# A decoder layer on eight cores: whole first loads, own weight pieces among the key states, distances copied on chip

**Trace summary.** One profiled execution on the slowest core, in us unless ns is written; L12 is line 12 of the kernel. 1 busy time (PEld: TensorE's weight loads), 2 busy tenths in 40 slices (PEclk: granted clock), 3 DMA queues, 4 the chain that ended last, 5 costly groups with the idle time before them and its releaser, 6 DMA issues.

```text
span 861.4 us, 10592 instructions; the slowest of 8 cores (850.1 to 861.4 us)
## 1 busy us (share of the span) xinstructions
PE 730.9 (85%) x3729; PEld 366.1 (43%) x3729; DVE 194.3 (23%) x525; ACT 131.4 (15%) x222; POOL 89.2 (10%) x102
## 2 busy tenths in 40 slices
PE   5999999999999999999996997689767776665665
PEld 4655456644559646844442432233222222121111
DVE  3542201256745477300214000000000000000001
ACT  5631101111111113312101100001000000000010
POOL 0048406603200020000002000000000000000000
PEclk9888888888888999999997999999999999999999
DMA  8979998698789999999999999999999999999995
GB/s 221 334 253 316 295 271 302 232 313 230 243 270 323 337 354 334 339 341 347 329 342 337 348 334 342 342 344 337 345 334 344 340 341 338 342 341 337 342 341 171
DMA packets 44116, 271.94 MB, mean 316 GB/s; under 512 B 5793, under 2 KB 9377, under 8 KB 12193
## 3 DMA queue, kind: packets, MB, share of 16 engines
q1 hardware_dynamic: 43490, 268.65, 93.4%
q10 hardware_dynamic: 576, 2.62, 0.8%
HBM read 268.63 MB, written 2.62 MB: 315 GB/s over the span
## 4 chain that ended last, share of the span: by engine, by line
PE 54%; SPq 27%; DMA 12%; DVE 3%; issue 2%; ACT 1%; DVEq 0%; ACTq 0%
SPq L605 27%; PE ps L712 25%; DMA raw<-w 11%; PE ps L663 6%; PE ps L650 5%; PE ps L788 4%; PE ps L703 2%; PE ps L746 2%; PE ps L730 1%; PE ps L708 1%; PE ps L807 1%; PE ps L817 1%; PE ps L762 1%; DMA raw<-x_t 1%; PE ps L640 1%
## 5 line engine op out<-in xcount | busy, mean ns | idle before, releaser
L712 PE MATMUL ps<-raw,h_st 128*64 128x512 f32 x704 | 171.0, 613 | 60.4 <-DMA raw<-w 54.5
L712 PE MATMUL ps<-raw,f_st 128*64 128x512 f32 x352 | 87.1, 611 | 46.2 <-DMA raw<-w 46.2
L712 PEld LDWEIGHTS ps<-raw,h_st 128*64 128x64 f32 x704 | 50.6, 139 | 163.0 <-issue 162.3
L712 PE MATMUL ps<-raw,h_dil 128*64 128x512 f32 x416 | 116.5, 698 | 0.0
L712 PEld LDWEIGHTS ps<-raw,f_st 128*64 128x64 f32 x352 | 26.2, 138 | 106.4 <-issue 106.2
L788 PEld LDWEIGHTS ps<-fold,ev 128*128 128x128 f32 x408 | 52.3, 199 | 38.5 <-issue 38.0
L788 PE MATMUL ps<-fold,ev 128*128 128x64 f32 x408 | 58.6, 288 | 2.2 <-ACT ev L1002 2.2
L1296 DVE TENSOR_TENSOR f_st<-ps,act_t 128x256 f32<-128x256 f32 x11 | 4.7, 425 | 240.4 <-PE ps L788 240.4
L712 PEld LDWEIGHTS ps<-raw,h_dil 128*64 128x64 f32 x416 | 30.5, 153 | 60.6 <-issue 60.2
L663 PE MATMUL ps<-a_both,heavy_high 128*128 128x512 f32 x128 | 46.3, 447 | 0.0
L1002 ACT ACTIVATE ev<-ps,rstd 128x512 f32<-128x512 f32 x22 | 15.1, 687 | 177.5 <-PE ps L712 176.1
(11 more groups left out here) (220 smaller groups left out, 711.2 us busy)
## 6 DMA issues: line engine op xcount, KB each, us to landing
raw<-w SPq DMA_DIRECT2D x234, 1024.0 KB, 32.3
raw<-wh SPq DMA_DIRECT2D x7, 1024.0 KB, 10.4
raw<-x_tok SPq DMA_DIRECT2D x4, 1024.0 KB, 11.9
raw<-x_t SPq DMA_DIRECT2D x3, 1024.0 KB, 13.3
raw<-w SPq DMA_DIRECT2D x8, 256.0 KB, 21.6
raw<-wh SPq DMA_DIRECT2D x4, 256.0 KB, 8.1
raw<-x_t SPq DMA_DIRECT2D x4, 256.0 KB, 7.7
u_d<-u_st ACTq DMA_DIRECT2D x1, 1024.0 KB, 10.9
```

What stands on the lines that cost most here:

```text
L712: mm = nc.tensor.matmul(o[rows, :], own(4 * j + k), w[:, k, :], start=first and k < 2, stop=last and k >= 2)
```

**Old kernel.**

| what | value |
|---|---|
| time, median of 2 runs | 855.99 us (855.53 to 856.45) |
| the profiled execution | 862.94 us, span 861.4 us on its slowest core |
| spans of the eight cores | 850.1 to 861.4 us |
| TensorE busy | 730.9 us (85%) |
| VectorE, ScalarE, GpSimd busy | 194.3, 131.4, 89.2 us |
| moved by DMA | 271.94 MB, 316 GB/s over the span |
| chain that ended last | TensorE 54%, SyncE's queue 27%, DMA 12% |

**Computes.**

```python
h = rms_norm(x, norm_mix_pre)
q, k, v, u, gate_a, gate_s = jnp.split(h @ w_in, IN_SPLITS, axis=-1)
# 12 heads in three groups of (window, dilation): (128, 1), (512, 4), (2048, 16)
attn = softmax_mix(dilated_window_attention(q, k, v, slopes, window, dilation))
attn_branch = attn @ w_attn_up
y = jax.nn.gelu(s5_ssm(u, ...))                 # diagonal state space over positions
ssm_branch = (y @ w_glu_v) * jax.nn.sigmoid(y @ w_glu_g)
merged = jax.nn.sigmoid(gate_a) * attn_branch + jax.nn.sigmoid(gate_s) * ssm_branch
x = x + rms_norm(merged @ w_out, norm_mix_post)
h = rms_norm(x, norm_ffn_pre)
f = (jax.nn.silu(h @ w_ffn_gate) * (h @ w_ffn_up)) @ w_ffn_down
return x + rms_norm(f, norm_ffn_post)
```

**Modification.** The first heavy piece and the first block of x are loaded like the others, in one load of 1 MB each, and the loads of the three small parameters stand behind them. In the stream of pieces the first key piece goes ahead of the last two own pieces of chunk 11; these are now computed behind the first and the second key state, and the first own piece of chunk 12 between the last two score units. The last heavy group has seven own pieces instead of nine. The distances are stored for one head and loaded into 32 partitions, and GpSimd copies them to the other three blocks of 32 partitions.

```diff
@@ def stream():
     order = [("own", n, j) for n in range(C_KEYS) for j in range(4)]
-    order += [("key", j) for j in range(4)]
+    order[-2:-2] = [("key", 0)]
+    order += [("key", j) for j in range(1, 4)]
     order += [("own", n, j) for n in range(C_KEYS, C_VO) for j in range(4)]
...
-M_KEY, M_TOKEN, M_GLU = M["key", 0], M["token", 0], M["own", C_GLU, 0]
+M_KEY, M_K1, M_TOKEN, M_GLU = M["key", 0], M["own", C_K1, 0], M["token", 0], M["own", C_GLU, 0]
...
-OWN_IN_GROUP = (0, 2, 3, 7, 8, 9, 10, 9)
+OWN_IN_GROUP = (0, 2, 3, 7, 8, 9, 10, 7)
@@ def unit_order():
-    order += [("g", 0, 0), ("g", 0, 1)]
+    order += [("g", 0, 0), ("p", M_KEY + 1), ("g", 0, 1), ("p", M_KEY + 2)]
     for i in range(8):
         order += [("s", i // 2, i % 2)] + ([("g", (i + 2) // 2, i % 2)] if i < 6 else [])
-    order += own_units(M_KEY + 4, M_TOKEN - M_KEY - 4)
+    order[-1:-1] = [("p", M_K1)]
+    order += own_units(M_K1 + 1, M_TOKEN - M_K1 - 1)
...
-SOFTMAX = AT["p", M_KEY + 10]
+SOFTMAX = AT["p", M_K1 + 6]
...
-            (AT["p", 38], 0), (AT["g", 2, 1], AT["g", 3, 1]), (AT["s", 3, 0], AT["p", M_KEY + 4]))
+            (AT["p", 38], 0), (AT["g", 2, 1], AT["g", 3, 1]), (AT["s", 3, 0], AT["p", M_K1]))
...
-U_LOAD_AT = (19, 37, M_KEY + 5)
+U_LOAD_AT = (19, 37, M_K1 + 1)
...
-TILEWISE = (("h", 0), ("x", 0), ("p", PIECES - 2), ("p", PIECES - 1))
+TILEWISE = (("p", PIECES - 2), ("p", PIECES - 1))
@@ SyncE
-            for k in range(4):
-                load_tile(LOADS[0], k)
-                load_tile(LOADS[1], k)
-            parameters()
-            for load in LOADS[2:]:
+            for load in LOADS:
+                if load == ("x", 1):
+                    parameters()
...
-                if load == ("p", M_KEY + 3):
+                if load == ("p", M["key", 3]):
                     sp.wait_ge(heavy_done, 4 * HEAVY - 4)
-                    sp.dma_start(dist[:], A["dist"]).then_inc(late_in, 16)
+                    sp.dma_start(dist[0:32, :], A["dist"]).then_inc(late_in, 16)
@@ VectorE, softmax_max
-                    dve.wait_ge(late_in, 16)
+                    dve.wait_ge(dist_spread, 3)
@@ GpSimd, after the tables
+            pool.wait_ge(late_in, 16)
+            for head in range(1, HEADS):
+                nc.gpsimd.tensor_copy(dist[32 * head:32 * head + 32, :], dist[0:32, :]).then_inc(dist_spread, 1)
+                pool.wait_ge(dist_spread, head)
@@ def distances(core):
-    return np.tile(np.concatenate(out, axis=1).astype(np.float32), (HEADS, 1))
+    return np.concatenate(out, axis=1).astype(np.float32)
```

More of the change, by code:

```diff
@@ L293, in loads_into @@
     if kind == "h":
-        return i // 2 + (i % 2)
-    heavies = sum(1 for h in range(1, HEAVY) if OWN_RAW + h % 2 == slot_of(load))
+        return i // 2 + 1
+    heavies = sum(1 for h in range(HEAVY) if OWN_RAW + h % 2 == slot_of(load))
     return heavies + sum(1 for x in LOADS[:LOADS.index(load) + 1]
@@ L489, in build @@
         f_made = sem("f_made")
+        dist_spread = sem("dist_spread")
         row_in, turned_x2, kept_x2 = sem("row_in"), sem("turned_x2"), sem("kept_x2")
@@ L718, in key_states @@
                 if i == 0:
-                    pe.wait_ge(*arrived(("p", M_KEY + j)))
+                    pe.wait_ge(*arrived(("p", M["key", j])))
                 if j == i == 0:
@@ L725, in key_states @@
                     pe.wait_ge(g_low, 2 * j + i - 1)
-                w = raw[slot_of(("p", M_KEY + j))][:, :].rearrange("p (h n) -> p h n", n=512)
+                w = raw[slot_of(("p", M["key", j]))][:, :].rearrange("p (h n) -> p h n", n=512)
                 for a in range(2):
```

**Estimate beforehand.** TensorE was taken to bound the kernel to 247 us, the DMA engines from 262 us. Start +2.2, key stage -1.5 and distances -0.6 summed to +0.1, about 856; predicted 856.0 us, range 853.0 to 859.0.

**Effect.** The edit cost 0.58% of the run time.

The changed kernel takes 859.05 us (median of 11 runs, 857.82 to 860.82) beside 855.06 us of the kernel before (10 runs): ratio 1.0058, 95% interval 1.0041 to 1.0074. The medians are 4.0 us apart, just above the range that was given. Times are medians, and ratios are of the fast runs alone, as in some executions one die runs longer at a lower clock, so the two can differ a little.

A forecast was written before the change was run, and what follows sets the result against it.

The forecast's parts named there:

- the end is the moment of DMA saturation plus fixed bytes: Whole kernel: from 262 us the DMA share stays 1 at about 340 GB/s, so moving the saturation moment moves the end.
- the start costs 2.2 us: Kernel start: TensorE waits for the whole 2 MB instead of first quarters, so it starts likeliest 2.2 us later.
- the forecast's 1.5 to 3.3 us: Kernel start: the range given for how much later TensorE starts, with 2.2 us likeliest.
- the whole lag is passed on: Up to 247 us: TensorE has no gap, so its late start counts in full, +2.2 us.
- the key stage gives back 1.5 us: Key stage: two own pieces move behind the first key state, so first scores and waiting loads come sooner, -1.5 us.
- the short distance load gives 0.6 us: Distance load: 512 KB become 128 KB, 1.1 us at 340 GB/s, counted as -0.6 because DMA engines had 14% idle.
- the copies cost nothing: Distances: the three GpSimd copies end well before softmax and add no time.
- forecast's own slower case: First blocks land at 13 us, the 4 us lag passes on whole, the key stage returns nothing: 860 us; no chance given.

**Why the forecast of no change was wrong.**

The main cause of the 4 us (855.06 to 859.05 us, ratio 1.0058) is the late start of TensorE: with the first heavy piece (the first 1 MB of the weights used for all tokens) and the first x block in one load each, it starts 3.9 us later, and since it bounds the kernel up to about 225 us, the weight loads that wait for the slots it frees are late as well. Two things show it. By 225 us, before the first key state, cores 0 to 5 had already moved 1.3 MB less (62.8 instead of 64.1 MB in the mean), which is 3.9 us at the 340 GB/s of the later stages. And with more matmuls put into the heavy stage of the kernel before, so that TensorE bounds it at the full clock too, the whole first loads alone took the time from 856.4 to 862.3 us (ratios to the kernel before 1.0251 and 1.0327), while the new key order and the short distance load, with the quarters kept, left it where it was within the noise (1.0253).

- **That the end is the moment of DMA saturation plus fixed bytes: right.** From 262 us on both kernels move 339 GB/s at a share of 1.00 on core 0. The time went before that: on core 0 the mean of the first 262 us fell from 287 to 280 GB/s, 1.8 MB; less the 0.4 MB that the change saves, this is 4.2 us of loading.
- **That the start costs 2.2 us: the mechanism was right, the size was not.** TensorE began at 12.8 us instead of 8.9 in the mean of the eight cores, so the term was 3.9 us. Some 0.5 us of the shortfall is the starting point: 9.39 us was read on the slowest core, whose first matmul was the latest of the eight. The rest is the second megabyte, for which the forecast took 10 to 12 us, as if fewer issues and longer packets were a gain in time to the first use; on core 3 it was in at 12.39 us. They did move more, 206 GB/s instead of 130 in the first ten microseconds on core 0. But both whole loads have to be in before the first matmul, and the four loads behind them, now issued from 5 us on instead of 10, share the DMA engines: of the 2.57 MB that core 3 had moved by 12.39 us, about 0.4 MB were theirs, which is 1.2 us at the 321 GB/s of that stretch (an estimate). The Trainium skill ("DMA: Bandwidth & Descriptors", section "Rules for kernel authors") asks for 1 MiB or more per load for the most bandwidth; the trace agrees as to bandwidth, and shows that the first loads of this kernel are paid in latency. The low end of the forecast's 1.5 to 3.3 us should also have read 1.3 (10 + 0.7 - 9.39).
- **That the whole lag is passed on: nearly right in the measured runs, and only under its condition.** On cores 0 to 5 the second heavy piece began 3.2 us later in the median (24.2 to 27.4 us) and the eighth still 3.5 us later (209.2 to 212.7): little was made good in 185 us. On a chip that granted the full clock the same whole loads, alone in the kernel before, did not move the time of the slowest core clear of noise (ratios 1.0003 and 1.0008), though they lengthened the mean span of the eight cores by 2.7 and 1.8 us; there the DMA engines were at a share of 0.99 to 1.00 between 60 and 100 us, where in the changed kernel at the clock of 0.81 it was 0.85 to 0.90.
- **That the key stage gives back 1.5 us: wrong, nothing of it was seen.** The scores did come sooner: counted from the start of the eighth heavy piece, the first began 2.3 us sooner in the mean of cores 0 to 5, where the forecast had 1.6. The step that failed is what this is worth. The forecast read the stretch from 247 to 262 us, with a DMA share of 0.86, on the slowest core, whose clock stayed at 0.81 until 282 us. On cores 0 to 5 the share was 1.00 to 1.04 in that stretch before the change, so there was no room for loads to move earlier. TensorE did lose a wait of 2.17 us on core 3, and got waits of 1.18 us for a load and of 4.07 instead of 1.46 us for VectorE in its place; all of them lie where the DMA engines are the bound, and the gap in bytes at 330 us, less the 0.4 MB of the distances, was that of 225 us. With the key order alone in the kernel before the ratio was 1.0001 (0.9972 to 1.003) at the full clock.
- **That the short distance load gives 0.6 us: too small to be seen.** The runs with and without it differ by less than their intervals of some 0.3%. That the copies cost nothing was right; on core 3, the slowest of the changed kernel:

```profile
L1617 POOL COPY dist<-dist x3: 1029/1033/1097, 259.5 to 261.8; 32x1024 f32<-32x1024 f32 x3
```

  They end at 263 us, and softmax first reads the distances at 303.6 us.

With 3.5 us for the start, as it stood at the eighth heavy piece, and nothing for the other two, the sum is 855.06 + 3.5 = 858.6 us, 0.5 us below the measured time and at the lower edge of its interval (858.6 to 861.4). The forecast's own slower case, with the lag of 4 us passed on whole and nothing from the key stage, gave 860. What stays open: in the run with added work the whole loads cost 5.9 us, of which the end of the heavy stage shows 2.9; and the parts were not timed one by one at the lower clock, so that the start is the cause there rests on the bytes in the traces and on the runs with added work.

**What to carry to other kernels.**

Load the first operands in small pieces: the first matmul needs a quarter of them, and where TensorE was the bound behind it, 3.9 us of late start were still 3.5 us after 200 us. A stretch is read from a core that is like the others; look at the granted clock of all cores before a stretch of the slowest one goes into a sum. Whether a lag counts is decided by which engine is the bound until the two cross: here the same whole first loads cost the slowest core nothing clear of noise where the clock was full, and the whole change cost it 4 us where the clock was 0.81.

**What was not expected of the hardware.**

The kernel before took 855.06 us in the runs of the comparison and 835.5 to 837.2 us in the later ones, on two chips. In the profiled executions of the first the granted clock was 0.81 between about 18 and 179 us on cores 0 to 5, and 1.00 from there to 225 us though TensorE was still busy without a gap (before the change, on core 0: 0.81 from 60 to 100 us, 1.00 from 200 to 225 us). Two cores, 6 and 7, had 1.00 throughout the heavy stage in the profiled execution of the changed kernel and were done 22 us earlier, at 833.5 us. The Trainium skill ("TensorE: Matmul & The Clock Gate", section "Seeing it yourself") tells of a limiter that takes a whole die to 13/16 of the clock, 81.2%, and advises to budget 1.95 GHz for sustained dense matmul on all cores. The level agrees with the rows at 0.81.
